# A fused two-block network on one core: five reorderings between TensorE's panels and the engines that feed them

## The chip, the core and the metric

One NeuronCore of a Trainium2 chip runs the whole program. The metric is the device time of one execution in microseconds (us); the median of three runs is quoted. Five engines work side by side and meet only at semaphores: PE (TensorE, matrix products into PSUM), DVE (VectorE), ACT (ScalarE), POOL (GpSimd) and SP (SyncE, which here only issues DMAs).

## The reference, cut to what matters

The input is 1024 tokens of 1024 features. Two blocks are computed, all in float32.

```
block 1:  h = rmsnorm(x, norm_mix)
          z = short_conv(h @ w_in + b_in)          # 3 x 1024 features, width 3 along tokens
          x0, x1, v = split(z);  s = v * x1
          g = filter(sin(sin(sin(feat@w1..)@w2..)@w3..) @ w_out) * decay, normalised
          x = x + (irfft(rfft(s) * rfft(g)) + s*skip) * x0 @ w_out + b_out
          x = x + (silu(n @ w_gate) * (n @ w_up)) @ w_down,   n = rmsnorm(x, norm_ffn)
          x = rmsnorm(x, norm_final)
block 2:  hx = rmsnorm(x)*(1+scale)+shift, the same for 256 context tokens
          4 heads of bidirectional gated linear attention, gated, @ w_branch_a
          multi-scale pooling, gated, @ w_branch_b
          x = x + gate * ((sigmoid(gA)*yA + sigmoid(gB)*yB) @ w_out)
          return rmsnorm(x)
```

## The kernel before, in words

**Layout.** Activations lie features on partitions, tokens along the row: a tile is 128 features by 1024 tokens, eight tiles (KT = 8) make an activation. X holds the residual, H and A hold operands split in two: `H[:, 0]` is a rounded high part, `H[:, 1]` the remainder (`lo`). Weights come as 181 panels of 1024 x 128, 512 KB each.

**A panel.** SP loads panel n into `wraw[n % 2]` once the split of panel n - 2 is done. POOL casts it to `whi` and subtracts to get `wlo` (`pair`, L1191 and L1193) once PE has finished panel n - 2 (`panel_done`), and counts `split_made`. PE (`panel_mm`, L1248) then does for each of eight k tiles `whi*hi`, `whi*lo`, `wlo*hi`, each in two matmuls of 512 tokens: 48 matmuls. A result of [128, 1024] fills one of four PSUM slots; jobs take the slots in turn and `free` waits for the evacuation of the job four back. The weights' split therefore runs one panel ahead of PE at most.

**A norm.** ACT squares eight tiles (`square`), DVE adds them up (`add_square`, L1938), PE sums over partitions (`norm_sums`, L1270), DVE and ACT make the reciprocal root (ACT Ln and Exp, L1568 and L1569, then a Newton step on DVE, `newton`), PE spreads it back over partitions (`norm_spread`, L1279). Every multiplication by PSUM's copy of it follows.

**The start.** Panels `zin0` to `zin3` project the first two pairs of signal tiles; the norm's factor R1 is applied behind the projection (`z_tile`, L2035, `s_conv`), so PE can begin on `H[:, 1, k]` as soon as DVE made it (`gained_lo`, L2005). `mlp0`, `mlp1`, `mlp2` are the three layers of the filter's network, each followed by a range reduction on DVE (`argument`) and a sine on ACT. `ztap` follows: twelve more panels with the filter's taps between them. The order of jobs is the table PHASES.

**First output projection (`wout`).** Its first two panels are taken in turns, since their operand tiles arrive one by one.

**Last down projection (`down2`).** DVE, per tile: adds PSUM to X (L2262), adds two squares from ACT (L1938, two accumulators), then makes the remainder of the gained tile (L2268). PE follows with panel `lrx`, k 0 to 4, then `norm_sums` over both accumulators, then k 5 to 7, then `norm_spread`.

**Heads.** DVE and ACT run head 0 written out and heads 1 to 3 in a loop (`heads_dve`, `heads_act`). After it the eight attention tiles are split into A in the order O_ORDER = 0, 4, 2, 3, 7, 6, 1, 5 (ACT L1852, DVE L2322), each from its buffer or reloaded from DRAM, and `mixa` begins on each as it is made. Between the fourth and fifth tile ACT waits for the last store of the gate and issues four loads of the stored gates (L1861).

**The close.** After `mixb`, ACT issues eight loads of the saved residual (L1918) into XN, a buffer that lies on A; DVE scales them (L2384). `wout2` is eight panels; behind each, DVE adds into XN (L2393), ACT squares, DVE adds up. Then `norm4`: sums, root, spread, eight multiplications of [128, 1024] (L1968), each tile stored by ACT (L1923).

```
            panel_jobs("wout2", 2, H, ready=(m_lo, 0))
            norm_sums("norm4", (TT[2], n4, KT + 2))
            norm_spread("norm4", n4, nr)
```

Of the kernel before, what the change touches and what calls it, by code (L numbers as in the profile page):

```python
# [18 lines left out]
F32 = mybir.dt.float32  # L19
# [98 lines left out]
def ztap_aux(*job):  # L118
# [4 lines left out]
PHASES = [("mlp0", 1, 0), ("zin0", 1, 1), ("norm1", 1, 0), ("zin1", 1, 1), ("mlp1", 1, 0), ("zin2", 1, 1),  # L123
          ("mlp2", 1, 0), ("zin3", 1, 1), ("ztap", len(ZTAP), len(ZPANELS)), ("sfwd", len(SFWD), X0_SFWD),
# [15 lines left out]
for _j in range(6):  # L140
# [3 lines left out]
           ("pool", 24, 16), ("gb", 8, 8), ("mixb", 8, 8), ("normf", 1, 0), ("wout2", 8, 8), ("norm4", 1, 0)]  # L144
J0, N0, A0 = {}, {}, {}
_j = _n_ = 0
for _name, _jobs, _pan in PHASES:
# [4 lines left out]
NPANELS = NSPLIT + GROUPS  # L152
# [6 lines left out]
       "norm3s": 1, "normc": 1, "lrx": 1, "heads": HA * HEADS, "pool": 8, "norm4": 1}  # L159
# [31 lines left out]
def program(nc, d, out):  # L191

    ctx = ExitStack()
    with ctx:
# [64 lines left out]
        zp = at("zp", [P, T + 2], RT)  # L259
        R1 = at("R1", [P, T], RT + 4128)  # L260
# [54 lines left out]
        XN = at("XN", [P, KT, T], RA)  # L315
# [337 lines left out]
        def heads_act(act, h, ch, first=False):  # L653
# [114 lines left out]
            A_(nr[:, 0:8], nr[:, 0:8], ACT.Exp, scale=-0.5).then_inc(o_r0, 1)  # L768
            gate_a(1)
# [9 lines left out]
        def heads_dve(dve, h, ch, first=False):  # L779
# [153 lines left out]
            V_.tensor_tensor(r, r, q, ALU.mult).then_inc(o_r, 1)  # L933
            dve.wait_ge(o_rb, h + 1)
# [17 lines left out]
        def _(sp):  # L952
# [3 lines left out]
            def panel(n, s):  # L956

                sp.dma_start(wraw[:, s, :, :], d["panels"][ds(n, 1), :, :].rearrange("a p (k m) -> (a p) k m", k=8)
                             ).then_inc(raw_in[s], 16)

            panel(0, 0)
            sp.dma_start(vec[:, :], d["vec"]).then_inc(vec_in, 16)
            xv = d["xT"].rearrange("(k p) t -> p k t", p=P)
            for k in range(4):
                sp.dma_start(X[:, 2 * k:2 * k + 2, :], xv[:, 2 * k:2 * k + 2, :]).then_inc(x_in[k], 16)
# [155 lines left out]
            sp.wait_ge(panel_done, N0["up2"])  # L1121
            sp.dma_start(CX[:, :, :], d["ctxT"].rearrange("(k p) t -> p k t", p=P)).then_inc(cx_in, 16)
# [49 lines left out]
            panels(n + 1, NSPLIT)  # L1172
# [54 lines left out]
        def _(pe):  # L1227
# [67 lines left out]
            def project(phase, u, ready=None):  # L1295
                n = N0[phase] + u
                pe.wait_ge(split_made, n + 1)
                free(phase, u)
                panel_mm(ps[slot(phase, u)], n % 2, H, T, 8, ready).then_inc(panel_done, 1)

            project("zin0", 0, (n1.lo, 0))
            pe.wait_ge(const_in, 16)
            norm_sums("norm1", (TT[2], n1, KT + 2))
            project("zin1", 0)
            norm_spread("norm1", n1, nr)
            pe.wait_ge(filt_in, 208)
            mlp("mlp1", 0, fw2, fh, (sin_made, 1))
            project("zin2", 0)
            mlp("mlp2", 0, fw3, fh, (sin_made, 2))
            project("zin3", 0)  # L1310
            def tap_values(m):
                o = ztap_job("value", m)
                free("ztap", o)
                for c in range(2):
# [1256 lines left out]
```

## Time and profile before

| | before |
|---|---|
| median of 3 runs | 2433.01 us (2432.05 to 2435.51) |
| profiled execution, its own time | 2434.14 us |
| its span, first to last instruction | 2432.3 us |
| mean granted TensorE clock | 0.987 of full |
| PE busy | 2364.2 us, 97% |
| DVE / ACT / POOL busy | 1111.7 / 610.6 / 658.3 us |
| DMA | 211.66 MB, mean 87 GB/s |

The profile is of one execution. PE's busy time is that of its pipelined matmuls, and a matmul at half clock counts as busy for twice as long, so 97% is not all useful work. A small f32 matmul shows as two records. The idle time in brackets at the end of a timeline row is that engine's, with what ended it.

### The profile page before, as it was taken

How to read it: one execution, taken by the hardware profiler on the slowest of the kernel's cores; microseconds unless marked ns; L12 is line 12 of the kernel's file. 1: busy time of each engine (PE TensorE's matmuls, PEld its weight loads, DVE VectorE, ACT ScalarE, POOL GpSimd, SP SyncE). 2: the span in 40 equal slices, each digit the busy share in tenths (PEclk: the TensorE clock that was granted, in tenths of full speed). 3: DMA queues.
4: the chain of work that ended last, by engine and by line, in shares of the span. 5: the costliest groups of instructions: out<-in, count | busy, mean ns of one | idle time of the engine just before them, and what ended most of it. 6: DMA issues, size and time to landing. Idle time of an engine off the chain costs nothing.

```text
span 2432.3 us, 29258 instructions
## 1 busy us (share of the span) xinstructions
PE 2364.2 (97%) x11724; PEld 1905.9 (78%) x11724; DVE 1111.7 (46%) x1141; ACT 610.6 (25%) x679; POOL 658.3 (27%) x380
## 2 busy tenths in 40 slices
PE   7999999899999999999998999999999999999996
PEld 5666773478888888888887988888897877778885
DVE  6756445542762165313366826372732134400543
ACT  4333323512110001002133636362622011111101
POOL 2212210233333333323342212212222333322321
PEclk9999999999999999999998999999999999999998
DMA  4133239512221222112112102120215211112231
GB/s 156 51 122 123 82 138 353 206 44 78 95 91 47 87 78 103 44 42 78 43 61 112 43 26 64 36 69 26 78 34 190 98 66 57 57 44 78 89 118 69
DMA packets 77549, 211.66 MB, mean 87 GB/s; under 512 B 24214, under 2 KB 28120, under 8 KB 77210
## 3 DMA queue, kind: packets, MB, share of 16 engines
q1 hardware_dynamic: 64794, 172.72, 20.7%
q10 hardware_dynamic: 8288, 29.36, 3.2%
q0 software_dynamic: 4384, 8.40, 1.1%
q8 instruction: 61, 1.00, 0.2%
q14 instruction: 22, 0.18, 0.0%
HBM read 165.36 MB, written 40.37 MB: 85 GB/s over the span
## 4 chain that ended last, share of the span: by engine, by line
PE 75%; DVE 3%; ACT 1%; issue 1%; DVEq 0%; POOL 0%; ACTq 0%; POOLq 0%
PE ps L1248 63%; PE ps L555 5%; DVE T L1938 1%; PE ps L1543 1%; PE ps L602 1%; PE ps L623 1%; PE ps L584 1%; PE ps L621 1%; PE ps L622 1%; PE ps L1270 1%; DVE X L2262 0%; DVE XN L1968 0%; PE ps L1279 0%; PE ps L512 0%; ACT T L1802 0%
## 5 line engine op out<-in xcount | busy, mean ns | idle before, releaser
L1248 PE MATMUL ps<-H,whi 128*128 128x512 f32 x4000 | 1084.9, 393 | 13.0 <-DVE H L2005 10.0
L1248 PEld LDWEIGHTS ps<-H,whi 128*128 128x128 f32 x4000 | 752.3, 189 | 188.6 <-issue 25.2
L1248 PE MATMUL ps<-H,wlo 128*128 128x512 f32 x2000 | 618.8, 391 | 0.0
L1191 POOL CAST whi<-wraw 128x1024 fp32r<-128x1024 f32 x174 | 183.3, 1053 | 1565.7 <-PE ps L1248 831.6
L1193 POOL TENSOR_TENSOR wlo<-wraw,whi 128x1024 fp32r<-128x1024 f32 x178 | 452.2, 2541 | 47.0 <-ACT whi L698 33.1
L1248 PEld LDWEIGHTS ps<-H,wlo 128*128 128x128 f32 x2000 | 377.3, 189 | 79.3
L1248 PE MATMUL ps<-A,whi 128*128 128x512 f32 x1472 | 396.0, 391 | 7.5 <-DVE A L2322 4.9
L1248 PEld LDWEIGHTS ps<-A,whi 128*128 128x128 f32 x1472 | 277.4, 189 | 66.1 <-issue 5.3
L1248 PE MATMUL ps<-A,wlo 128*128 128x512 f32 x736 | 227.5, 390 | 0.0
L1248 PEld LDWEIGHTS ps<-A,wlo 128*128 128x128 f32 x736 | 138.8, 189 | 29.0
L2178 DVE TENSOR_TENSOR T<-ps,T 128x1024 f32<-128x1024 f32 x22 | 26.9, 1224 | 155.8 <-PE ps L1248 155.8
L2262 DVE TENSOR_TENSOR X<-ps,X 128x1024 f32 x24 | 29.3, 1223 | 143.1 <-PE ps L1248 142.7
L1767 ACT ACTIVATE A<-T 128x1024 f32 (+1 forms) x22 | 23.3, 1061 | 232.8 <-DVE T L2181 232.8
L2181 DVE TENSOR_TENSOR T<-T,T 128x1024 f32<-128x1024 f32 x22 | 73.6, 3345 | 2.5 <-ACT T L1764 1.4
L2198 DVE CUSTOM_DVE_ANT_0 T<-mw,crep 128x1024 f32<-128x1024 f32 x48 | 72.6, 1513 | 2.8 <-ACT crep L1781 0.7
L1938 DVE TENSOR_TENSOR T<-T,T 128x1024 f32<-128x1024 f32 x40 | 61.4, 1534 | 23.1 <-ACT T L1753 11.5
L555 PE MATMUL ps<-whi,H 128*128 128x256 f32 x512 | 64.4, 284 | 1.8 <-ACT whi L698 1.8
L555 PEld LDWEIGHTS ps<-whi,H 128*128 128x128 f32 x512 | 62.5, 192 | 2.6 <-issue 2.1
L2370 DVE TENSOR_TENSOR T<-X,ps 128x1024 f32<-128x1024 f32 x8 | 9.8, 1221 | 119.6 <-PE ps L1248 119.6
L1764 ACT ACTIVATE T<-T 128x1024 f32<-128x1024 f32 x22 | 23.3, 1061 | 158.8 <-DVE T L2176 158.8
L2034 DVE TENSOR_SCALAR zp<-cst,vec 128x2 f32<-128x2 f32 x24 | 8.7, 362 | 108.9 <-PE ps L1248 105.3
L925 DVE TENSOR_TENSOR T<-T,T 128x1024 f32<-128x1024 f32 x4 | 4.9, 1225 | 102.6 <-ACT T L753 102.6
(345 smaller groups left out, 2343.6 us busy)
## 6 DMA issues: line engine op xcount, KB each, us to landing
wraw<-in_panels SPq DMA_DIRECT2D x181, 512.0 KB, 3.5
mw<-in_modp SPq DMA_DIRECT2D x24, 512.0 KB, 3.5
g<-gsp SPq DMA_DIRECT2D x16, 512.0 KB, 3.7
gr<-g SPq DMA_DIRECT2D x16, 512.0 KB, 9.4
bs<-s SPq DMA_DIRECT2D x16, 512.0 KB, 9.5
YB<-yi POOLq DMA_DIRECT2D x14, 512.0 KB, 8.9
X<-in_xT SPq DMA_DIRECT2D x4, 1024.0 KB, 9.8
s<-sa SPq DMA_DIRECT2D x8, 512.0 KB, 2.6
```

The source lines that it names most:

```text
L555: last = mm(p(u)[:, t * DV:(t + 1) * DV], operand(act, a, k, (t0 + t) * P, P), w[:, :, k, :], start=(k == 0 and a == 0 and w is whi), stop ...
L584: last = mm(chunk(p(14 + dr), c), chunk(KD[dr], c), chunk(QD[dr], c), start=True, stop=True)
L602: last = mm(p(u)[:, (c % 4) * DV:(c % 4 + 1) * DV], KDT[dr][:, c, :], V[:, c, :], start=True, stop=True)
L621: mm(o, V[:, c, e * P:(e + 1) * P], chunk(SCO[0], c), start=True, stop=False)
L1191: nc.gpsimd.tensor_copy(whi[:, s, :, :], wraw[:, s, :, :]).then_inc(hi_made, 1)
L1193: nc.gpsimd.tensor_tensor(wlo[:, s, :, :], wraw[:, s, :, :], whi[:, s, :, :].bitcast(F32), ALU.subtract).then_inc(split_made, 1)
L1248: last = mm(p[:, c * step:(c + 1) * step], w[:, ws, k, :], operand(act, a, k, c * step, step), start=(q == 0 and w is whi and a == 0), sto ...
L1938: V_.tensor_tensor(acc, acc, tile, ALU.add).then_inc(n.acc, 1)
L2178: V_.tensor_tensor(TT[2][:, :], ps[us][:, :], TT[3][:, :], ALU.mult).then_inc(evac[us], 1)
L2181: V_.tensor_tensor(TT[2][:, :], TT[2][:, :], TT[0][:, :], ALU.mult).then_inc(ff_prod, 1)
L2198: i_ = V_.tensor_tensor_reduce(mprod[:, :], mw[f % 2][:, :], crep[:, w * D:(w + 1) * D], 1.0, 0.0, ALU.mult, ALU.add, macc[:, f % 8, w:w + 1])
L2262: V_.tensor_tensor(x, ps[slot(ph, u)][:, :], x, ALU.add).then_inc(evac[slot(ph, u)], 1)
```

## The change

Five places are rewritten; the arithmetic stays the same, save that the filter's bias is multiplied by its frequency beforehand.

1. **Start.** The vector of constants is loaded first and the first X load is cut in two. ACT makes all eight high parts before any square, and casts panel 1; DVE makes all eight remainders, then panel 1's `wlo`; POOL does only panel 0 and waits. PE takes `zin1` ahead of the norm's sums and the spread in the middle of `zin2`. The argument's multiply-add moves from DVE to ACT (`filter_layer`). Signal tiles are done in pairs with two row buffers (zp, zq). The third filter layer goes behind panel 4.
2. **wout.** Panel 0's last three k steps go together, then panel 1's.
3. **down2.** DVE's loop is written out, and the remainder of tile e - 1 goes between tile e's addition and its squares.
4. **Last head** is written out, with the splits of the first two attention tiles inside it.
5. **Close.** XN is X. Residual tiles are loaded while `mixb`'s tiles are merged. The projection's eight panels are run for tokens 0 to 511, then loaded and split again for 512 to 1023; each half has its own sums, root and spread, and the first half is finished and stored under the second's matmuls. SP stores the first half and half of the second, ACT the rest.

```diff
-PHASES = [("mlp0", 1, 0), ("zin0", 1, 1), ("norm1", 1, 0), ("zin1", 1, 1), ("mlp1", 1, 0), ("zin2", 1, 1),
-          ("mlp2", 1, 0), ("zin3", 1, 1), ("ztap", len(ZTAP), len(ZPANELS)), ("sfwd", len(SFWD), X0_SFWD),
+PHASES = [("mlp0", 1, 0), ("zin0", 1, 1), ("zin1", 1, 1), ("norm1", 1, 0), ("zin2", 1, 1), ("mlp1", 1, 0),
+          ("zin3", 1, 1), ("mlp2", 1, 0), ("ztap", len(ZTAP), len(ZPANELS)), ("sfwd", len(SFWD), X0_SFWD),
...
+CLOSING = [("woa", _u, 0, _u) for _u in range(8)] + [("wob", _u, 1, _u) for _u in range(2)]
+CLOSING += [("woc", _u, 1, 2 + _u) for _u in range(6)]
...
-        XN = at("XN", [P, KT, T], RA)
+        XN = X
...
# heads_act, last head, ahead of gate_a(1)
+            if last:
+                for q in range(2):
+                    act.wait_ge(on_in[q], 16)
...
+                    A_(A[:, 0, O_ORDER[q], :], TT[q][:, :], ACT.Copy).then_inc(za_hi, 1)
+                for q in range(2):
+                    act.wait_ge(za_lo, q + 1)
+                    act.dma_start(TT[q][:, :], ond[O_ORDER[6 + q], :, :]).then_inc(on_in[q], 16)
...
# SP
+            sp.dma_start(vec[:, :], d["vec"]).then_inc(vec_in, 16)
             panel(0, 0)
-            sp.dma_start(vec[:, :], d["vec"]).then_inc(vec_in, 16)
-            for k in range(4):
+            for k in range(2):
+                sp.dma_start(X[:, k, :], xv[:, k, :]).then_inc((cx_in, x_in[0])[k], 16)
+            for k in range(1, 4):
                 sp.dma_start(X[:, 2 * k:2 * k + 2, :], xv[:, 2 * k:2 * k + 2, :]).then_inc(x_in[k], 16)
...
-            panels(n + 1, NSPLIT)
+            panels(n + 1, NSPLIT - KT)
+            for n in range(NSPLIT - KT, NSPLIT):
+                sp.wait_ge(split_made, n - 1)
+                panel(n, n % 2, n - KT)
+            for k in range(KT):
+                sp.wait_ge(n4.h, k + 1)
+                sp.dma_start(out[k * P:(k + 1) * P, 0:TH], XN[:, k, 0:TH]).then_inc(out_st, 16)
...
# PE
             project("zin0", 0, (n1.lo, 0))
             pe.wait_ge(const_in, 16)
+            project("zin1", 0)
             norm_sums("norm1", (TT[2], n1, KT + 2))
-            project("zin1", 0)
+            project("zin2", 0, part=range(KT - 4))
             norm_spread("norm1", n1, nr)
+            project("zin2", 0, part=range(KT - 4, KT))
             pe.wait_ge(filt_in, 208)
             mlp("mlp1", 0, fw2, fh, (sin_made, 1))
-            project("zin2", 0)
-            mlp("mlp2", 0, fw3, fh, (sin_made, 2))
             project("zin3", 0)
...
-            for part in (range(KT - 3), range(KT - 3, KT - 2), range(KT - 2, KT - 1), range(KT - 1, KT)):
+            for part in (range(KT - 3), range(KT - 3, KT)):
                 for u in range(2):
                     output(u, part)
...
-            panel_jobs("wout2", 2, H, ready=(m_lo, 0))
-            norm_sums("norm4", (TT[2], n4, KT + 2))
-            norm_spread("norm4", n4, nr)
+            closing(*CLOSING[0], range(KT - 1))
+            closing(*CLOSING[1], range(2))
+            closing(*CLOSING[0], range(KT - 1, KT))
+            closing(*CLOSING[1], range(2, KT))
+            for j in CLOSING[2:10]:
+                closing(*j)
+            half_sums("norm4", 0)
+            for j in CLOSING[10:12]:
+                closing(*j)
+            half_spread("norm4", 0)
+            for j in CLOSING[12:]:
+                closing(*j)
+            half_sums("norm5", 1)
+            half_spread("norm5", 1)
...
# ACT, start
             for k in range(KT):
-                act.wait_ge(x_in[k // 2], 16)
+                act.wait_ge(x_in[k // 2] if k else cx_in, 16)
                 gained_hi(n1, X[:, k, :], H[:, 0, k, :], vcol("norm_mix", k))
+            act.wait_ge(raw_in[1], 16)
+            act.wait_ge(hi_made, 1)
+            A_(whi[:, 1, :, :], wraw[:, 1, :, :], ACT.Copy).then_inc(hi_made, 1)
...
+                if last:
+                    for e in range(KT):
+                        down_out(e, e // 4, e % 4)
+                        if e:
+                            gx_low(e - 1)
+                        add_square(nf1, e, TT[2][:, :], TT[0][:, :], 1)
+                        add_square(n3, e, TT[3][:, :], TT[1][:, :], 1)
+                    gx_low(KT - 1)
...
# DVE, close
+            for j in CLOSING[:10]:
+                if j[2] == 0:
+                    residual_tile(j[3])
+                half_out(*j)
+            half_rstd("norm4", 0)
+            for j in CLOSING[10:12]:
+                half_out(*j)
+            dve.wait_ge(evac[slot("norm4", 0)], turn("norm4", 0) + 1)
             for k in range(KT):
...
+                half_tile(k, 0, TT[3])
+                if k % 3 == 2:
+                    half_out(*CLOSING[12 + k // 3])
+            for j in CLOSING[14:]:
+                half_out(*j)
+            half_rstd("norm5", 1)
+            dve.wait_ge(n4.rb, 2)
+            for k in range(KT):
+                half_tile(k, 1, ps[slot("norm5", 0)])
```

In the new closing, `closing(phase, u, h, e)` is one half panel: 8 k tiles by three matmuls of 512 tokens, 24 in all. `half_out` adds [128, 512] from PSUM into XN, waits for ACT's square of it and adds that up; `residual_tile` scales a whole residual tile; `half_tile` is the last multiplication of 512 tokens.

DVE at the very start, before (H is the operand pair, T_68 the sum of squares, T_66 and T_67 ACT's squares):

```order
L2005 SCALAR_TENSOR_TENSOR H<-X,vec,H 128x1024
L1938 TENSOR_TENSOR T_68<-T_68,T_66 128x1024
L2005 SCALAR_TENSOR_TENSOR H<-X,vec,H 128x1024
L1938 TENSOR_TENSOR T_68<-T_68,T_67 128x1024
L2005 SCALAR_TENSOR_TENSOR H<-X,vec,H 128x1024
```

and in the changed kernel, where the five small constants' instructions stand ahead of these:

```order
L2133 SCALAR_TENSOR_TENSOR H<-X,vec,H 128x1024 x8
L2151 TENSOR_TENSOR wlo<-wraw,whi 128x1024
L2064 TENSOR_TENSOR T_68<-T_68,T_66 128x1024
L2064 TENSOR_TENSOR T_68<-T_68,T_67 128x1024
L2064 TENSOR_TENSOR T_68<-T_68,T_66 128x1024
```

The remainders, which PE waits for, have moved ahead of all additions, which only the norm's sums wait for.

DVE in `down2`, one tile before (in a loop of four per trip):

```order
L2262 ISA
L2262 TENSOR_TENSOR X<-ps,X 128x1024
L1938 TENSOR_TENSOR T_68<-T_68,T_66 128x1024
L1939 REGISTER_ALU
L1938 TENSOR_TENSOR T_69<-T_69,T_67 128x1024
L2267 REGISTER_ALU
L2268 ISA
L2268 SCALAR_TENSOR_TENSOR H<-X,gfm,H 128x1024
```

and the last two tiles of the changed kernel:

```order
L2401 TENSOR_TENSOR X<-ps,X 128x1024
L2406 SCALAR_TENSOR_TENSOR H<-X,gfm,H 128x1024
L2064 TENSOR_TENSOR T_68<-T_68,T_66 128x1024
L2064 TENSOR_TENSOR T_69<-T_69,T_67 128x1024
L2406 SCALAR_TENSOR_TENSOR H<-X,gfm,H 128x1024
```

The remainder H of the tile before now stands between the addition into X and the sums of squares, where DVE had nothing to do until ACT's squares came.

PE at the end of the program, before (whi and wlo are the weight parts, T_68 the sums, nr the roots):

```order
L1248 MATMUL ps<-H,whi 128x512 x4
L1248 MATMUL ps<-H,wlo 128x512 x2
L1256 REGISTER_ALU
L1256 COMPARE_AND_BRANCH
L1270 MATMUL ps<-cst,T_68 128x1 x8
L1279 MATMUL ps<-cst,nr 128x128 x8
```

and in the changed kernel:

```order
L1600 MATMUL ps<-H,whi 128x512 x2
L1600 MATMUL ps<-H,wlo 128x512
L1600 MATMUL ps<-H,whi 128x512 x2
L1600 MATMUL ps<-H,wlo 128x512
L1609 MATMUL ps<-cst,T_68 128x1 x4
L1616 MATMUL ps<-cst,nr 128x128 x4
```

The last sums and spread have half their length; the other half of both now stands inside the projection.

## Rows read from the trace of the kernel before

**Rows 1.** The page, busy time, share of the span and instructions by engine.
```profile
PE 2364.2 (97%) x11724; PEld 1905.9 (78%) x11724; DVE 1111.7 (46%) x1141; ACT 610.6 (25%) x679; POOL 658.3 (27%) x380
```
**Rows 2.** Waits of PE: engine line waited for: us in total, times, longest.
```profile
PE ps L1270 <- DVE T L1938: 10.3, 2, 6.0
PE ps L1248 <- DVE H L2005: 10.0, 5, 5.2
PE ps L1467 <- DMA YB<-yi: 5.9, 1, 5.9
```
**Rows 3.** Timeline of the start: start us, us, engine line op, [idle before <-releaser].
```profile
5.55 1.04 POOL L1179 CAST whi<-wraw 128x1024 fp32r<-128x1024 f32 x1 [5.10 <-DMA wraw<-in_panels]
...
9.40 1.28 ACT L1582 ACT_TABLE_LOAD   x1 [9.40 <-DMA X<-in_xT]
...
13.40 2.04 PE L1248 MATMUL ps<-H,whi 128*128 128x512 f32 x4 [5.24 <-DVE H L2005]
...
18.10 2.10 POOL L1179 CAST whi<-wraw 128x1024 fp32r<-128x1024 f32 x1 [9.09 <-DMA wraw<-in_panels]
...
21.20 3.41 DVE L1938 TENSOR_TENSOR T<-T,T 128x1024 f32<-128x1024 f32 x1
...
34.84 1.84 PE L1270 MATMUL ps<-cst,T 128*128 128x1 f32 x16
...
49.35 1.88 PE L1287 MATMUL ps<-fh,fw 128*128 128x512 f32 x4
...
90.64 1.07 PE L1248 MATMUL ps<-H,whi 128*128 128x512 f32 x4
```
**Rows 4.** Chain that ended last, the stretch of the last projection.
```profile
2317.65 87.09 PE ps L1248 x384
```
**Rows 5.** Timeline, third panel of the first output projection.
```profile
502.32 1.21 PE L1248 MATMUL ps<-A,whi 128*128 128x512 f32 x4 [2.33 <-POOL wlo L1193]
```
**Rows 6.** Timeline, last two tiles of the last down projection.
```profile
1290.58 1.22 DVE L2262 TENSOR_TENSOR X<-ps,X 128x1024 f32 x1
...
1292.51 2.40 POOL L1193 TENSOR_TENSOR wlo<-wraw,whi 128x1024 fp32r<-128x1024 f32 x1
...
1293.23 4.03 DVE L1938 TENSOR_TENSOR T<-T,T 128x1024 f32<-128x1024 f32 x2 [1.44 <-ACT T L1802]
...
1297.53 1.29 DVE L2268 SCALAR_TENSOR_TENSOR H<-X,gfm,H  x1 [0.27 <-DVE T L1938]
...
1304.01 6.96 PE L1270 MATMUL ps<-cst,T 128*128 128x1 f32 x32 [5.98 <-DVE T L1938]
...
1317.68 1.95 PE L1279 MATMUL ps<-cst,nr 128*128 128x128 f32 x16
```
**Rows 7.** Busy time by stretch: PE, PEld, DVE, ACT, POOL, PEclk, DMA share, GB/s.
```profile
1304.00:1311.00 7.00, 6.99 (x33) 7.00 (x34) 1.28 (x1) 0.66 (x1) 0.00 (x0) 0.50 0.68 281
```
**Rows 8.** Timeline between the last head and the first mixing projection.
```profile
1832.58 2.20 SPq L1171 DMA_DIRECT2D T<-ond  x4
...
1850.29 2.04 PE L1248 MATMUL ps<-A,whi 128*128 128x512 f32 x4 [4.87 <-DVE A L2322]
...
1851.75 2.87 ACTq L1861 DMA_DIRECT2D X<-gad  x4
...
1854.67 1.06 ACT L1852 ACTIVATE A<-KT 128x1024 fp32r<-128x1024 f32 x1 [3.03 <-issue]
```
**Rows 9.** Timeline of the tail, from DVE's last addition into XN.
```profile
2404.98 1.28 DVE L2393 SCALAR_TENSOR_TENSOR XN<-ps,mod,XN 128x1024 f32 x1 [6.94 <-PE ps L1248]
...
2409.06 3.54 PE L1270 MATMUL ps<-cst,T 128*128 128x1 f32 x16 [4.34 <-DVE T L1938]
...
2415.43 3.75 PE L1279 MATMUL ps<-cst,nr 128*128 128x128 f32 x16 [2.83 <-DVE nr L1947]
2419.22 9.62 DVE L1968 SCALAR_TENSOR_TENSOR XN<-XN,vec,ps 128x1024 f32<-128x1024 f32 x8 [3.85 <-PE ps L1279]
```
**Rows 10.** The page's DMA issues: xcount, KB each, median us from issue to landing.
```profile
wraw<-in_panels SPq DMA_DIRECT2D x181, 512.0 KB, 3.5
```

More of the change, by code:

```diff
@@ L151 @@
 NSPLIT = _n_
[L152 removed]
+NPANELS = NSPLIT - KT + GROUPS
 V_PANEL = N0["heads"] + 3
@@ L777, in gate_dve, with heads_dve @@
                                     ).then_inc(evac[slot("heads", 0)], 1)
-        def heads_dve(dve, h, ch, first=False):
+        def heads_dve(dve, h, ch, first=False, last=False):
             V_ = nc.vector
@@ L1550, in _, with closing, half_sums, half_spread @@
             norm_spread("normf", nf1, nr[:, 8:16])
-            panel_jobs("wout2", 2, H, ready=(m_lo, 0))
-            norm_sums("norm4", (TT[2], n4, KT + 2))
-            norm_spread("norm4", n4, nr)
+            def closing(phase, u, h, e, part=range(KT)):
+                n, p = N0[phase] + u, ps[slot(phase, u)]
+                if part[0] == 0:
+                    pe.wait_ge(split_made, n + 1)
+                    free(phase, u)
+                for k in part:
+                    if h == 0:
+                        pe.wait_ge(m_lo, k + 1)
+                    for w, a in ((whi, 0), (whi, 1), (wlo, 0)):
+                        last = mm(p[:, 0:TH], w[:, n % 2, k, :], H[:, a, k, h * TH:(h + 1) * TH],
+                                  start=(k == 0 and w is whi and a == 0), stop=(k == KT - 1 and w is wlo))
+                if part[-1] == KT - 1:
+                    last.then_inc(panel_done, 1)
+            def half_sums(phase, h):
+                free(phase, 0)
+                pe.wait_ge(n4.acc, KT * (h + 1) + 2)
+                for c in range(TH // P):
+                    last = mm(ps[slot(phase, 0)][:, c:c + 1], chunk(TT[2], h * TH // P + c), ones[:, 0:1],
+                              start=True, stop=True)
+                last.then_inc(aux_done, 1)
+            def half_spread(phase, h):
+                pe.wait_ge(n4.r, h + 1)
+                for c in range(TH // P):
+                    last = mm(chunk(ps[slot(phase, 0)], c), nr[:, 4 * h + c:4 * h + c + 1].to_broadcast([P, P]), ident,
+                              start=True, stop=True)
+                last.then_inc(n4.rb, 1)
+            closing(*CLOSING[0], range(KT - 1))
[12 more added lines that the diff above has]
+            half_spread("norm5", 1)
         @block.scalar
```

275 lines of the change are left out of this document (182 added, 93 removed).

## The prediction

> **What bounds the kernel now.** I read the page first: PE is busy for 97% of the span [rows 1], and every weight panel of 48 matmuls costs 87.09/8 = 10.89 us at full clock, 0.227 us a matmul [rows 4]. A gain can only come from time in which PE is idle or runs slowly, so I then listed PE's waits [rows 2]. The long ones are few: norm sums waiting for DVE (10.3 us), the first projections waiting for DVE's remainders (10.0), one wait for a DMA in the spectral stage (5.9), and the first mixing projection waiting 4.87 for DVE [rows 8]. To them I add what PE's idle time costs behind it. Beside a gap of 5.98 us the 32 records of the norm sums take 6.96 us, and the granted clock of that stretch is 0.50, that is 1.2 instead of 2.4 GHz [rows 6, 7]; the 16 records of the first norm sums, run without a gap, take 1.84 us [rows 3], so 32 should take 3.7. Last I read the timeline at the five places of the change. The sums below are against the profiled span of 2432.3 us. Its own time was 2434.14, 1.1 above the median of the runs.
>
> **Start.** PE begins its first panel at 13.40 at half clock (2.04 us for four matmuls against 1.07) and reaches panel 5 at 90.64 [rows 3]. In the new order I build this up.
> - The first tile of X: before, POOL got panel 0 at 5.55 and ACT got 1 MB of X at 9.40 [rows 3]; now a tile of half a MB comes first and should land about half way, at 7.5 to 8. ACT's copy is 1.1 us, DVE's remainder 1.3 (as its sister in [rows 6]), so PE begins near 10.5; panel 0's split is done by 9.
> - ACT and DVE now spend one instruction of 1.1 to 1.3 us a tile instead of two, and POOL's subtraction of panel 1, which stretched a DVE addition to 3.41 us [rows 3], is gone from this stretch. X and panel 1 are all landed by 18.10 [rows 3], so the last remainder is made near 21. PE, with two steps at half clock (2.5 us extra), is the slower one and ends `zin0` at 24.
> - `zin1` to 34.9. Its `wlo` is made by DVE at 22. The eight additions follow at 1.25 us, one of them held 2.4 us by POOL's next split: ready at 35, just in time. I book no wait.
> - From there work only: sums 1.8, `zin2` 10.9, spread 1.95 [rows 6] in its middle, `mlp1` 1.9 [rows 3], `zin3` 10.9, panel 4 10.9, `mlp2` 1.9. The root (DVE 0.2 + ACT 1.7 + DVE 2.2) lies under four k steps of 5.4 us. DVE's argument and sine chain, some 6 us a layer, lies under whole panels; without that cover it would cost its 6 us.
> - Panel 5 begins at 75.2: **-15.4 us**. Bounds: -10 if the sums come 5 us late at the hand-over, -18 if PE's clock rises a step earlier and X comes at 7.
>
> **wout.** PE waits 2.33 us for the third panel's split [rows 5], since its two buffers come free together at the end of a pair taken in turns. Now the first comes free three k steps (4.1 us) before the second, more than POOL's split of 3.5. **-2.2 us**, bounds 0 and -2.4.
>
> **down2.** DVE's turn of a tile is 1.22 (addition), 1.44 idle until ACT's first square, 4.03 for two additions that need 2.45 (POOL's subtraction at 1292.51 stands in the way), 0.27, then 1.29 (remainder): 8.15 us [rows 6]. PE's panel here has six k tiles, 8.17 us, so DVE never catches up: it begins tile 6 at 1290.58, when PE is 0.3 us from the end of panel 7, a whole tile or 7.8 us late. The change puts the 1.29 us into the idle 1.44. A turn becomes 6.7: over seven tiles that is 10 us, more than the 7.8, so DVE ends at PE's heels. The last panel ends at 1290.9, the squares are summed by 1298, and PE, which has five k steps of `lrx` until 1297.9, goes on. Saved: the gap of 6, 3.3 of the sums and 2.5 of the last three k steps, all run at half clock before [rows 6, 7]. The spread stood at 1317.68 and comes at 1306. **-11.6 us**. Bounds: -4 if DVE is still 4 us late and the clock falls all the same, -12.5.
>
> What the row shows about the lock: 4.03 for 2.45 ended 1.1 us after POOL's subtraction ended, and such a DVE instruction has two inputs in SBUF. The Trainium skill (SBUF — State Buffer, Who interferes with whom) says that DVE with two SBUF inputs and GpSimd exclude each other for a whole instruction, whichever began first; the trace agrees. It speaks against this change: the moved remainder has two SBUF inputs and falls just where POOL splits, once DVE has caught up. By the rule a turn would be 7.3 rather than 6.7 us and this term -11 instead of -11.6.
>
> **Last head.** PE waits 4.87 us, then runs two steps at half clock (2.5 us more) [rows 8]. The tiles' reload is issued at 1832.58 and lands within 5 us, so the first two can be split by 1840, and PE goes on at 1845.45. But the third needs the last head's products, whose high part ACT makes from 1847.2: its remainder is ready near 1850.2, a gap of 2.1. The fifth stands behind four gate loads of 2.87 us that ACT issues (before, it was copied at 1854.67 [rows 8]); with two copies less ahead of them I get 1852.5 and a remainder at 1854.9, a second gap of 1.9. The first `mixa` panel then ends at 1860.4 instead of 1863.9. DVE's two extra instructions fit between its newton step and the spread, where it waited 3.7 us. **-3.5 us**, bounds -1 (half clock after the gaps) and -7.
>
> **Close.** Tokens in halves leave the projection at 384 matmuls of 512 tokens, 87.1 us. Inside come half the sums and half the spread, 0.9 + 1.0 at full clock: +2.0. POOL now splits 16 panels, 3.5 us in every 5.44. The tail before, from the last matmul to the end, is 27.6 us [rows 9]: 4.35 until the sums, 3.54 of them, 2.83 for the root, 3.75 for the spread, 9.62 for eight tiles and 3.4 for the last store. Three instructions at half width take some 1.8 us off the first (2.6 left), the sums halve to 1.8, the root stays 2.8, the spread halves to 1.9, the eight multiplications to 5.35 (0.67 each: half of 1.07 plus 0.13 fixed), the last store to 3.2. Sum 17.6 with gaps. The residual is loaded earlier than before; DVE had caught up on it long before the end, so that is worth nothing. **-8.0 us** net, bounds -3 and -9.5. A DMA's fixed cost is given by the Trainium skill (DMA: Bandwidth & Descriptors, setup and completion) as about 2 us whatever its size; by it the halved store is an estimate of 2.6, and the term would be 0.6 better.
>
> **Sum:** -15.4 - 2.2 - 11.6 - 3.5 - 8.0 = -40.7 on 2432.3, so a span of 2391.6 and against the median 2433.0 a time of **2392 us**. Nothing between the places looks tied to absolute time: DMAs are issued by semaphores of the program, so each later stage should shift whole.
>
> **Rivals.**
> - **A: only half of start and down2.** The additions come 3 us late at the hand-over, DVE stays 4 us behind in `down2`. For it: both margins are under 1 us in my account. Against it: both accounts already hold a full lock wait of 2.4 or 1.6 us. Price +3 and +7.6: 2403.
> - **B: the start's gain is eaten later.** If the filter's or the signal's DRAM round trips set the pace behind the panels, 15 us vanish there: 2407. For it: PE does wait 5.9 us for a DMA there [rows 2]. Against it: that is one wait, for a transfer whose input PE itself makes just before.
> - **C: the close is bound by the weight lane.** A half panel gives load and split 5.44 us of PE's time. A load lands in 3.5 us [rows 10] and is issued a panel ahead, so the split is what counts: 0.3 + 1.0 + 2.4 = 3.7 from `panel_done` to `split_made` [rows 3, 6]. A DVE instruction with two SBUF inputs that begins ahead of each of POOL's two adds 1.2 apiece: 6.1. At 6.1 PE waits 0.7 in each of 16: 2403. If the waits bring the clock down to 1.2 GHz, as they did elsewhere [rows 7], a half panel takes 10.9: 16 x 5.44 = +87, so 2479, **slower than before**. The whole forecast gain, 41/16 = 2.6 us a half panel, is used up from 8.0 us on. For it: POOL at 64% of the stretch and DVE with two such instructions a tile. Against: gaps of 2.33 us and less did not lower the clock in [rows 5].
> - **D: the change doesn't do what it says.** The order printed shows it does; only the gains of the last head could be hidden by the later tiles: 2395, inside the range.
>
> **How the numbers follow.** My forecast (2384 to 2399) 0.70; A 0.15; B 0.06; C at 6.1 us 0.05, C with the clock down 0.01; better than 2384 0.03. The range 2383 to 2404 holds the forecast, its bounds in part and A. A measurement of this kernel tells 0.2%, 5 us, from nothing. Faster by over that 0.97, within it 0.01, slower 0.02.
>
> **What would show it.** Right: panel 5 begins near 75; the sums in `down2` take 3.7 us for 32 records with a gap under 1 us; the first mixing panel ends about 15 us after the last head's last panel with two gaps near 2; last matmul to end under 19 us and no PE wait for `wlo` in the close. Wrong: a gap over 2 us ahead of the first norm's sums, half clock in the close, or PE waiting for DMA longer than before in the spectral stage.

## The result and the profile after

The changed kernel takes 2410.61 us, the median of four runs (2409.66 to 2412.07); the kernel before took 2434.15 beside it (2432.05 to 2435.51). The ratio is 0.9904, 95% interval 0.9891 to 0.9917. It is 23.5 us faster, where 41 were forecast; the time lies outside the range of 2383 to 2404. The profiled span is 2409.2 us.

The page of the changed kernel, busy time by engine (answers to [rows 1]), and PE's waits (engine line waited for: us in total, times, longest; answer to [rows 2]):

```profile
PE 2359.0 (98%) x11724; PEld 1903.3 (79%) x11724; DVE 1150.3 (48%) x1168; ACT 625.6 (26%) x700; POOL 693.8 (29%) x394
```
```profile
PE ps L1281 <- DVE zp L2167: 7.0, 1, 7.0
PE ps L1506 <- DMA YB<-yi: 5.6, 1, 5.6
PE ps L1320 <- DMA fw<-in_fw: 4.3, 1, 4.3
PE ps L1303 <- DVE T L2064: 4.1, 1, 4.1
PE ps L1281 <- DVE H L2133: 4.1, 1, 4.1
```

The first line is new in this place and size: panel 4 waits for DVE to take `zin2` out of PSUM (before, PE waited for such an evacuation once, 1.4 us, ahead of `zin2`). The fourth is the gap at the norm sums that end `down2`, 4.1 instead of 5.98. The timeline shows both, PE and DVE (start us, us, engine line op, [idle before <-releaser]); the first rows answer to [rows 3], the later ones to [rows 6]:

```profile
12.14 2.05 PE L1281 MATMUL ps<-H,whi 128*128 128x512 f32 x4 [4.07 <-DVE H L2133]
...
62.47 4.46 DVE L2127 SCALAR_TENSOR_TENSOR fa<-fu,fa 128x1024 f32<-128x1024 f32 x3
66.97 2.72 DVE L2129 TENSOR_SCALAR fu<-fa 128x1024 f32<-128x1024 f32 x1
69.60 0.22 DVE L2166 TENSOR_SCALAR zp<-cst,vec 128x2 f32<-128x2 f32 x1
69.73 1.21 DVE L2167 TENSOR_TENSOR zp<-ps,R 128x1024 f32<-128x1024 f32 x1
...
71.09 2.04 PE L1281 MATMUL ps<-H,whi 128*128 128x512 f32 x4 [6.99 <-DVE zp L2167]
...
1237.88 1.22 DVE L2401 TENSOR_TENSOR X<-ps,X 128x1024 f32<-128x1024 f32 x1
...
1273.96 1.23 DVE L2401 TENSOR_TENSOR X<-ps,X 128x1024 f32<-128x1024 f32 x1
1275.22 1.28 DVE L2406 SCALAR_TENSOR_TENSOR H<-X,gfm,H 128x1024 fp32r<-128x1024 f32 x1
1276.16 1.25 POOL L1224 CAST whi<-wraw 128x1024 fp32r<-128x1024 f32 x1 [3.31 <-PE ps L1281]
1276.56 5.27 DVE L2064 TENSOR_TENSOR T<-T,T 128x1024 f32<-128x1024 f32 x2
1277.49 3.26 POOL L1226 TENSOR_TENSOR wlo<-wraw,whi 128x1024 fp32r<-128x1024 f32 x1
1281.86 1.23 DVE L2401 TENSOR_TENSOR X<-ps,X 128x1024 f32<-128x1024 f32 x1
...
1295.03 6.96 PE L1303 MATMUL ps<-cst,T 128*128 128x1 f32 x32 [4.08 <-DVE T L2064]
...
1307.38 1.95 PE L1312 MATMUL ps<-cst,nr 128*128 128x128 f32 x16
```

Panel 5 begins at 85.67, 5.0 us earlier than before and not 15.4. In `down2` a turn of DVE is 1281.86 - 1273.96 = 7.90 us, not 6.7. The spread stands at 1307.38, which is 10.3 earlier; DVE reads the last up panel out of PSUM at 1217.85 instead of 1224.95, so 7.1 of it were gained before `down2` began. The sums still run at half clock, as in [rows 7]; one row of busy time by stretch (PE, PEld, DVE, ACT, POOL, clock, DMA share, GB/s):

```profile
1295.00:1302.00 7.00, 6.97 (x33) 7.00 (x34) 1.20 (x1) 0.74 (x1) 0.00 (x0) 0.50 0.71 293
```

The mixing projection and the tail, which answer to [rows 8] and [rows 9], came close to the forecast:

```profile
1839.01 1.19 PE L1281 MATMUL ps<-A,whi 128*128 128x512 f32 x4 [2.25 <-DVE A L2477]
1842.40 1.19 PE L1281 MATMUL ps<-A,whi 128*128 128x512 f32 x4 [0.37 <-DVE A L2477]
...
2393.95 1.83 PE L1609 MATMUL ps<-cst,T 128*128 128x1 f32 x8 [2.39 <-DVE T L2551]
...
2398.66 2.08 PE L1616 MATMUL ps<-cst,nr 128*128 128x128 f32 x8 [2.87 <-DVE nr L2562]
...
2400.78 5.36 DVE L2566 SCALAR_TENSOR_TENSOR X<-X,vec,ps 128x512 f32<-128x512 f32 x8 [2.17 <-PE ps L1616]
```

So two terms failed, the start and `down2`. The experiments ask why, and what each part is worth.

### The profile page after: what moved, and what is told of

The parts are those of the page before. It is cut to its first block, busy times and chain, and to the rows that moved or that the text cites. A ratio compares the mean times of both kernels' runs of the same rounds, so it can differ in the third digit from the quotient of the medians.

```text
span 2409.2 us, 29188 instructions
## 1 busy us (share of the span) xinstructions
PE 2359.0 (98%) x11724; PEld 1903.3 (79%) x11724; DVE 1150.3 (48%) x1168; ACT 625.6 (26%) x700; POOL 693.8 (29%) x394
## 4 chain that ended last, share of the span: by engine, by line
PE 74%; DVE 4%; ACT 1%; issue 1%; POOL 0%; ACTq 0%; DMA 0%; DVEq 0%; POOLq 0%
PE ps L1281 59%; PE ps L560 5%; PE ps L1600 3%; DVE T L2064 1%; PE ps L1582 1%; PE ps L607 1%; PE ps L627 1%; PE ps L589 1%; PE ps L628 1%; PE ps L626 1%; DVE T L2437 0%; DVE X L2401 0%; DVE H L2442 0%; PE ps L1303 0%; ACT T L1901 0%
## 5 line engine op out<-in xcount | busy, mean ns | idle before, releaser
L1281 PEld LDWEIGHTS ps<-H,whi 128*128 128x128 f32 x3744 | 703.9, 189 | 174.5 <-issue 29.4
L1224 POOL CAST whi<-wraw 128x1024 fp32r<-128x1024 f32 x182 | 197.3, 1084 | 1539.0 <-PE ps L1281 817.1
L1281 PE MATMUL ps<-H,wlo 128*128 128x512 f32 x1872 | 578.9, 391 | 0.0
L1226 POOL TENSOR_TENSOR wlo<-wraw,whi 128x1024 fp32r<-128x1024 f32 x186 | 478.7, 2574 | 48.4 <-ACT whi L703 33.8
L1281 PEld LDWEIGHTS ps<-H,wlo 128*128 128x128 f32 x1872 | 353.1, 189 | 74.4
L2401 DVE TENSOR_TENSOR X<-ps,X 128x1024 f32 (+1 forms) x24 | 29.4, 1225 | 143.1 <-PE ps L1281 142.7
L2322 DVE TENSOR_TENSOR T<-T,T 128x1024 f32<-128x1024 f32 x22 | 73.6, 3347 | 2.5 <-ACT T L1863 1.4
L2064 DVE TENSOR_TENSOR T<-T,T 128x1024 f32<-128x1024 f32 x32 | 58.8, 1837 | 2.3 <-ACT T L1901 1.5
```

The costliest lines, as they stand in the source:

```text
L1281: last = mm(p[:, c * step:(c + 1) * step], w[:, ws, k, :], operand(act, a, k, c * step, step), start=(q == 0 and w is whi and a == 0), sto ...
L2064: V_.tensor_tensor(acc, acc, tile, ALU.add).then_inc(n.acc, 1)
L2322: V_.tensor_tensor(TT[2][:, :], TT[2][:, :], TT[0][:, :], ALU.mult).then_inc(ff_prod, 1)
L2401: V_.tensor_tensor(x, ps[slot(ph, u)][:, :], x, ALU.add).then_inc(evac[slot(ph, u)], 1)
```

## The experiments

All are compared with the kernel before on the same chip (2433.1 to 2434.5 us). The intervals reach some 4 us to either side. A difference to the changed kernel is one of two medians taken on different chips and is no surer than that, so for small parts I also use the distance between two places inside one profile.

### The start: order or lock?

**e1_zin2_early.** DVE evacuates `zin2` ahead of `argument(1)`:

```
-            for i in range(2):
-                first_z(2 * i)
+            first_z(0)
+            for i in range(2):
                 first_z(2 * i + 1)
...
                 if i == 0:
+                    first_z(2)
                     argument_turns(1)
                     argument_rest(1)
```

> The changed kernel with one edit: DVE takes zin2's panel out of PSUM ahead of argument(1), not behind it. Theory (order on DVE): panel 4 waits 7.0 us for that evacuation only because argument(1), 8.7 us, stands ahead of it. The evacuation then comes near 61.2 instead of 69.6, before zin3's panel ends at 63.5; the wait and the two k steps at half clock behind it go, 7.0 + 2.5 us: panel 5 begins at 76.2 instead of 85.67, and the whole takes 2401. Rival (the signal rows' chain itself is late, whatever the order): argument(1) now comes 1.4 us later, sine(1) with it, and mlp2 behind panel 4 takes over the wait; then PE waits 5 us or more at mlp2 and the time is 2407 or above.

Measured 2412.18 us (2408.43 to 2413.33), ratio 0.9905 [0.9887, 0.9923]: nothing gained. PE's wait for `zin2` is gone from the list, and another stands in its place, one step further than the rival had put it (timeline of e1, PE):

```profile
94.69 3.69 PE L1355 MATMUL ps<-wtap,hb 64*64 64x512 f32 x16 [7.54 <-ACT hb L1742]
```

The taps wait 7.5 us for the last filter sine. In the changed kernel they begin at 97.09, but at full clock (1.95 us for 16 matmuls); here they begin 2.4 us earlier and run at half clock (3.69), which eats most of it. My theory fell as stated: not the place of one evacuation was late, but DVE's whole chain. It is busy almost without a gap from the norm's root to the last `argument`, and whatever PE asks for at its end comes late.

**e2_start_no_sub.** POOL's subtraction of panels 2 to 5 on two columns only, which leaves out most of their low parts. For these panels `pair` is replaced by a function that ends so:

```
+            def bare(i):
...
+                    nc.gpsimd.tensor_copy(whi[:, s, :, :], wraw[:, s, :, :]).then_inc(hi_made, 1)
...
+                    nc.gpsimd.tensor_tensor(wlo[:, s, 0, 0:2], wraw[:, s, 0, 0:2], whi[:, s, 0, 0:2].bitcast(F32),
+                                            ALU.subtract).then_inc(split_made, 1)
```

> The changed kernel, where POOL's subtraction for panels 2 to 5 is cut to two columns (the low parts of these four panels are then mostly left out). Theory (order on DVE, lock only stretches it): DVE's stretched instructions (3.30 for a convolution, 4.46 and 2.72 in argument(1), 2.35 in the turns) fall back to 1.3 each, some 7 us of the chain, and the evacuation of zin2 comes near 62.5, so that the wait of 7.0 goes to under 1. If the lock has no part in it, the evacuation stays at 69.6 and the wait at 7.0. If half of it stays, both share the cause.

Measured 2402.85 us (one run), 7.8 less than the changed kernel. The same instructions on DVE as above, with no long subtraction on POOL beside them:

```profile
59.20 3.74 DVE L2139 SCALAR_TENSOR_TENSOR fa<-fu,fa 128x1024 f32<-128x1024 f32 x3
62.98 0.69 DVE L2141 TENSOR_SCALAR fu<-fa 128x1024 f32<-128x1024 f32 x1
63.59 0.22 DVE L2178 TENSOR_SCALAR zp<-cst,vec 128x2 f32<-128x2 f32 x1
63.72 1.22 DVE L2179 TENSOR_TENSOR zp<-ps,R 128x1024 f32<-128x1024 f32 x1
```

3.74 instead of 4.46, 0.69 instead of 2.72, three instructions ahead of them shorter too (0.68 for 2.35, 1.29 for 1.77, 1.94 for 3.30), and the evacuation at 63.72 instead of 69.73. PE's wait falls from 7.0 to 1.2 and the taps begin at 88.81, 8.3 us earlier. So DVE's chain sets the start, and some 6 us of it are time in which POOL's subtractions hold DVE.

**e5_argument2_early.** If DVE's chain is the bound, what PE needs soonest must come first. To e1 this adds:

```
                 for h in range(2):
+                    if i and h:
+                        argument_turns(2)
+                        argument_rest(2)
                     s_conv(2 * i + h, i, h, (zp, zq)[h])
...
```

It takes the same two calls out of their later place, and on ACT it puts the last sine ahead of panel 4's `middle`.

> As e1_zin2_early, and argument(2) comes ahead of the second half of signal rows 1 on DVE, with the last filter sine ahead of the fifth panel's convolution on ACT. e1 showed that the wait only changed its place: PE then stood 7.5 us at the taps for the last filter sine, since DVE is busy from 38 to 94 without a gap. Theory (DVE's order still has slack to give: what PE waits for must come first, the convolutions can come later): the last sine is ready near 88, the taps begin there instead of 97.1, panel 6 waits 1 to 2 us for the evacuation of panel 4, and the whole takes 2403. Rival (DVE's work up to the taps is the bound in any order, as both waits of 7 suggest): the wait comes back at panel 6 with 5 us or more, and the time stays at 2410.

Measured 2406.80 us (2404.57 to 2407.55), ratio 0.9887 [0.9870, 0.9903]: 3.8 us better than the changed kernel by the medians. No run of the one reaches a run of the other, though the two intervals overlap. The profile is of its fastest execution (2404.57). The taps begin at 86.08, 11 us earlier, with no wait, but panel 6 pays (timeline of e5, DVE and PE):

```profile
89.65 1.00 DVE L2165 TENSOR_SCALAR zp<-cst,vec 128x2 f32<-128x2 f32 x1
90.56 1.21 DVE L2166 TENSOR_TENSOR zp<-ps,R 128x1024 f32<-128x1024 f32 x1
...
91.92 1.16 PE L1281 MATMUL ps<-H,whi 128*128 128x512 f32 x4 [3.90 <-DVE zp L2166]
```

Theory and rival each hold in part: the order gives 4 us, and 3.9 come back as a wait for DVE one panel on.

### down2: a long turn, or a late start?

**e3_context_early.** DVE enters `down2` late: its first addition stands at 1237.88, 11.7 us after PE's first panel there ended (1218.01 + 8.17). Ahead of it stand sixteen instructions on the context's tiles, 10 us. This edit moves them, and PE's spread for them, one pair of up panels earlier:

```
-UPS[-1] = [("up2", 1), ("up2b", FPARTS[-1] // 2 - 1)]
+UPS[-1] = [("up2", 1), ("up2b", 1), ("up2c", FPARTS[-1] // 2 - 2)]
...
```

> The changed kernel, where the context norm's spread on PE and its sixteen instructions on DVE, 10 us, come one pair of up panels earlier, into a stretch where DVE waits 3.4 and 9.7 us in every 21.8. Theory (DVE starts down2 late and a turn of 7.9 cannot pay it back): DVE's first tile of down2 begins near 1227.5 instead of 1237.9, every turn stays under PE's 8.17, the sums wait less than 0.5 us instead of 4.1, their 32 records take 3.7 instead of 7.0, the spread comes at 1298.7 instead of 1307.4, and the whole takes 2402. Rival (the turn is what counts; the lock of DVE and POOL grows until DVE is again a tile late): the sums still wait over 2 us and the time is over 2407. Third (the context tiles delay the up pairs): PE waits over 2 us for the up evacuations and gives back what is gained.

Measured 2402.84 us (2401.90 to 2404.39), ratio 0.9870 [0.9852, 0.9888], 7.8 us better than the changed kernel. The theory holds up to the sums (timeline of e3, DVE and PE):

```profile
1218.43 1.22 DVE L2319 TENSOR_TENSOR T<-ps,T 128x1024 f32<-128x1024 f32 x1 [9.59 <-PE ps L1281]
...
1276.38 1.22 DVE L2401 TENSOR_TENSOR X<-ps,X 128x1024 f32<-128x1024 f32 x1 [1.11 <-PE ps L1281]
1277.63 3.41 DVE L2406 SCALAR_TENSOR_TENSOR H<-X,gfm,H 128x1024 fp32r<-128x1024 f32 x1
1280.96 2.47 DVE L2064 TENSOR_TENSOR T<-T,T 128x1024 f32<-128x1024 f32 x2
1284.54 1.23 DVE L2401 TENSOR_TENSOR X<-ps,X 128x1024 f32<-128x1024 f32 x1 [1.10 <-PE ps L1281]
...
1291.74 3.70 PE L1303 MATMUL ps<-cst,T 128*128 128x1 f32 x32 [0.51 <-DVE T L2064]
1295.30 2.02 PE L1281 MATMUL ps<-H,whi 128*128 128x512 f32 x4
...
1301.09 1.95 PE L1312 MATMUL ps<-cst,nr 128*128 128x128 f32 x16
```

Now DVE waits 1.1 us for PE in each turn, so its own work is 7.05 us: near the 7.3 that the lock rule gave. The 2.1 us that POOL costs fall on the moved remainder (3.41 against 1.28 without it). The sums wait 0.5 and run at full clock. Behind them the clock falls: the next step takes 2.02 us at a granted clock of 0.51 (1.2 GHz), the one after it 1.47, and the spread comes at 1301.09, not at 1298.7. PE's wait on the up pairs' evacuations is 0.5 in all: the third case did not come.

**e4_down2_no_sub.** POOL's subtraction of the eight panels split during `down2` on two columns only, as in e2 (most of their low parts are left out).

> The changed kernel, where POOL's subtraction for the panels split during down2 is cut to two columns (the low parts of eight panels are then mostly left out). Theory (POOL's subtraction is what stretches the additions): the two additions of a tile take 2.5 us instead of 5.26, a turn that is late takes 5.2 us instead of 7.89, DVE catches up by the third or fourth tile, the wait of 4.1 at the sums goes and the spread comes near 1299. Rival (DVE waits for ACT's squares): the additions stay near 5 us and the turn near 7.9.

Measured 2402.11 us (one run), 8.5 less than the changed kernel. The two additions take 2.48 us, a turn that is late takes 5.1 (1244.76 to 1249.88), DVE has caught up by tile 4, where it waits 2.29 us for PE, the sums run without a wait (3.63 us) and the spread stands at 1297.59. ACT's squares are not what makes a turn long.

**e9_undo_down2.** The changed kernel with DVE's loop over `down2` as it was.

> The changed kernel with DVE's loop of down2 as before (additions, then the same tile's remainder). The trace's shift says that this part is worth 3.2 us: 2413.8; the prediction's term of 11.6 would give 2422. The turn should be 8.15 again and the gap at the sums near 6.

Measured 2412.79 us (2410.62 to 2415.36), 2.2 above the changed kernel, with a gap of 5.98 at the sums. From DVE's first addition to the spread it takes 71.97 us (1237.13 to 1309.10), the changed kernel 69.50: this part is worth 2.2 by the medians, where the runs of the two kernels overlap, and 2.5 by the profiles, 2.8 when counted from DVE's reading of the last up panel (92.3 and 89.5). The turn was 8.15 only for the last three; the first four took 6.6 to 7.7, and so they did in the kernel before.

**e10_before_context.** The move of e3 alone, on the kernel before.

> The kernel before, with only the context norm's spread and tiles one pair of up panels earlier, and DVE's loop of down2 untouched. Theory (the late start makes DVE late, not the order inside a tile): a turn of 8.15 stays under PE's 8.17, so DVE begins each tile at PE's heels, the gap of 6 at the sums goes, and the time is 2434 - 9 = 2425 without the changed loop. Rival (the turn's length counts, a tile out of turn is needed): the gap stays over 3 us and the time is over 2429.

Measured 2422.71 us (2421.90 to 2427.80), ratio 0.9962 [0.9947, 0.9977]: 10.4 us faster than before by the medians and 9 by the ratio, with the old loop (timeline of e10, DVE and PE):

```profile
1227.29 1.22 DVE L2178 TENSOR_TENSOR T<-ps,T 128x1024 f32<-128x1024 f32 x1 [9.59 <-PE ps L1248]
...
1285.28 1.22 DVE L2262 TENSOR_TENSOR X<-ps,X 128x1024 f32 x1 [0.73 <-PE ps L1248]
1287.95 3.22 DVE L1938 TENSOR_TENSOR T<-T,T 128x1024 f32<-128x1024 f32 x2 [1.45 <-ACT T L1802]
1291.44 1.28 DVE L2268 SCALAR_TENSOR_TENSOR H<-X,gfm,H  x1 [0.27 <-DVE T L1938]
1293.44 1.23 DVE L2262 TENSOR_TENSOR X<-ps,X 128x1024 f32 x1 [0.72 <-PE ps L1248]
...
1299.93 3.63 PE L1270 MATMUL ps<-cst,T 128*128 128x1 f32 x32
1303.42 1.19 PE L1248 MATMUL ps<-H,whi 128*128 128x512 f32 x4
...
1307.64 1.95 PE L1279 MATMUL ps<-cst,nr 128*128 128x128 f32 x16
```

Even the old turn waits for PE (0.72) once DVE starts on time, and no gap is left at the sums. The turn of 8.15 in [rows 6] was itself a sign of lateness: the additions take 4.03 when DVE is a tile behind and meets the subtraction there, 3.22 when it is at PE's heels. The lateness, not the order inside a tile, cost the 9 to 10 us, and the change worked on the order.

The two profiles say more. From DVE's reading of the last up panel, for which it waits for PE in both, to the spread it takes 1307.64 - 1227.29 = 80.35 us with the old loop (e10) and 1301.09 - 1218.43 = 82.66 with the changed one (e3); e11 and e12 below, with the changed loop too, take 82.7 and 84.3. So once DVE is on time the changed order costs 2 to 4 us here, by these profiles (one for each kernel). It puts a remainder, held by POOL to 3.40 us, ahead of the last tile's additions, and these are what the sums wait for: they end 7.05 us after the last addition into X begins, against 5.88 in the old loop. PE then waits 0.5 us and runs its next steps partly at half clock, where e10 has no wait and full clock (1.19). The changed kernel with the early context and the old loop was not run.

### The other parts

**e6_undo_start, e7_undo_head, e8_undo_close.** The changed kernel with one part each as it was before.

> The changed kernel with the start as before (first tile of X with its pair, additions and remainders in turns, signal rows one by one, third filter layer ahead of zin3); the rest as changed. The trace's shift says that this part is worth 5.0 us: 2415.6. The prediction's term of 15.4 would give 2426.

> The changed kernel with the last head as before (in the loop; its first two mixing tiles split after it). The trace's shift says 4.3 to 4.5 us: 2415. The prediction's term of 3.5: 2414.

> The changed kernel with the last projection over whole rows, one norm and the eight tiles and stores at the end, as before. The trace's shift says 7.2 us: 2418; the prediction's term of 8.0: 2418.6. If the gain of this part came from something earlier than the last projection, the undone kernel would differ from the changed one ahead of it too.

- e6: 2415.77 us (2413.98 to 2418.50), the start is worth 5.2. Its profile is of its slowest execution, in which ACT got the first of X at 11.37 instead of the 9.40 of [rows 3], and is not used for this size.
- e7: 2413.95 us (2412.47 to 2415.59), the last head 3.3. From the last head's spread to the end of the span it is 585.6 us against 582.6: 3.0. A little less than the shift in the trace had said.
- e8: 2416.98 us (2415.65 to 2418.55), the close 6.4. From the spread of `normf` to the end of the span it is 115.9 against 109.4: 6.5. All of it lies inside the last projection and its tail.

With `wout`'s 2.5 from the trace (its third panel has no wait left; `wout` begins 4.45 us earlier and that panel 6.94) the parts sum to 5.2 + 2.5 + 2.3 + 3.2 + 6.5 = 19.7 of the 23.5 us. The rest is within the noise: the taps begin between 95.85 and 97.83 in six profiles with the changed start, and at 86.08 and 87.91 in e5 and e12. The two profiles themselves, before and changed, differ by 7.1 us ahead of `down2`, 3.2 more at its spread, 1.1 more at the last head's spread, 4.5 at the spread of `normf` and 7.2 at the end, 23.1 in all. The 1.1 are no gain of the change: one wait of PE for ACT's `LRT`, between `down2` and the last head, is 1.6 us in the profile before and 0.5 in the changed kernel's, and it takes either value with the same code around it (1.6 in e1, 0.5 in e3).

### Both repairs together

**e11_best.** e3 and e5, and DVE's clearing of `gacc` moved ahead of the signal rows.

> The changed kernel with e3_context_early and e5_argument2_early together, and the clearing of gacc moved ahead of the signal rows, where DVE waits 2.1 us for R1 (in e5 it stood, 0.9 us and a wait, in front of the evacuation that panel 6 waited 3.9 us for). From the runs: 2410.6 - 7.8 (e3) - 3.8 (e5) = 2399, and 1 to 2 us less for the clearing: 2397.5. If the two parts share their gain, it comes out over 2401.

Measured 2399.75 us (2397.72 to 2401.34), ratio 0.9864 [0.9846, 0.9882]. It beats both kernels, but the moved clearing gave nothing. The 0.9 us in front of panel 4's evacuation was filled at once (timeline of e11, DVE, POOL and PE):

```profile
87.84 2.10 DVE L2183 TENSOR_TENSOR S<-ca,cb__99 128x1024 f32<-128x1024 f32 x1
88.94 3.20 POOL L1226 TENSOR_TENSOR wlo<-wraw,whi 128x1024 fp32r<-128x1024 f32 x1
89.98 2.19 DVE L2166 TENSOR_SCALAR zp<-cst,vec 128x2 f32<-128x2 f32 x1
92.08 1.21 DVE L2167 TENSOR_TENSOR zp<-ps,R 128x1024 f32<-128x1024 f32 x1
93.44 2.04 PE L1281 MATMUL ps<-H,whi 128*128 128x512 f32 x4 [3.89 <-DVE zp L2167]
```

An instruction on two columns, 0.23 us elsewhere, takes 2.19 here and ends with POOL's subtraction.

**e12_best_again.** The same with the clearing left in its place.

> e3_context_early and e5_argument2_early together, with the clearing of gacc left where the changed kernel has it. In e11_best the clearing, moved ahead, made DVE's whole chain later, and the two-column instruction ahead of panel 4's evacuation then met POOL's subtraction and took 2.19 us instead of 1.00: panel 6 began at 93.4 instead of 91.9, and another wait of 1.9 came at 111.6. Theory (these two are all that e11 lost): panel 6 begins near 92, no wait at 111.6, 3 us less than e11: 2397. Rival (e5 and e3 share part of their gain): 2399 or above, as e11.

Measured 2401.85 us (2399.34 to 2404.02), ratio 0.9865 [0.9848, 0.9881]: the same as e11. There is no wait at 111.6, as expected, but panel 6 begins at 93.75, after the same wait of 3.90, since PE began its first panel 0.6 us later (12.35 and 11.79) and the first three k steps there took 2.04, 1.91 and 1.52 us against 2.04, 1.27 and 1.07 in e5. My account of e11's loss from one pair of profiles was wrong: the place of the clearing makes no difference that can be measured. Against the ratios of e3 (0.9870) and e5 (0.9887) the sum of the two gains would be 0.985; the intervals do not tell 0.9865 from it.

## Why the prediction was wrong

- **Start: -15.4 forecast, -5.0 to -5.2 measured.** The step that failed is "DVE's argument and sine chain lies under whole panels". I had costed `argument` at 6 us by itself and had not laid DVE's own queue out in time: evacuations, four convolution steps, a product and `argument(1)` follow each other, stretched by POOL's subtractions, and the evacuation that frees a PSUM slot stands at their end, at 69.73. Panel 5 was to begin at 75.2 and began at 85.67. Of these 10.5 us, 1.7 were there before panel 4 (ACT got the first tile of X at 8.96 and not by 8, and PE began at 12.14 and not 10.5), 7.0 are the wait, and 1.8 are left of 2.4 for the half clock behind it, since `mlp2` took PE 0.6 less than booked. e1 shows that moving the one evacuation only moves the wait, e2 that the chain's length decides. The bound of -10 allowed for late sums at the hand-over, but for no other late thing; the sums were not late (they follow `zin1` at 36.74 without a wait).
- **down2: -11.6 forecast, -2.2 to -3.2 measured.** The step that failed is "A turn becomes 6.7". It came to 7.90, since the two additions grew from 4.03 to 5.27. The lock rule had given 7.3, and e3 shows 7.05 for a DVE at PE's heels. But I priced the lock for a DVE that is on time, while it starts 11.7 us late; then each turn holds one whole subtraction between its two additions. The old turn was misread too: 8.15 is the length of the last three only; the first four, which [rows 6] do not show, took 6.6 to 7.7. At 7.9 against PE's 8.17 it recovers 5.3 us in seven turns, the first two being shorter, and 6.4 are left. "Bounds -4" was near, and its reason, DVE still 4 us late and the clock falling all the same, is what the trace shows.
- Neither term asked **where the lateness comes from**. [Rows 6] show a DVE one tile behind; the question "since when" leads to the context's tiles and to 9 to 10 us (e10), three to five times what the change took. With that repaired, the change in the order of a tile is a loss (80.35 against 82.66 us).
- **Last head: -3.5 forecast, -3.0 to -4.5 measured.** The first gap is 2.25 (2.1 forecast), the second 0.37 and not 1.9. The clock stayed up: 1.19 us for four matmuls instead of 2.04.
- **wout: -2.2 forecast, -2.5 measured.**
- **Close: -8.0 forecast, -6.4 to -7.2 measured.** The tail from the last matmul is 17.6 us as forecast: 2.39, 1.83, 2.87, 2.08 and 5.36, and 3.1 from the last tile to the end. The estimate that followed from the Trainium skill (DMA: Bandwidth & Descriptors, Anatomy of one DMA — SWDGE (gpsimd) path, the row on setup and completion, which is given for DMAs issued by GpSimd) had been 2.6 for this last piece: the 3.1 of this store, issued by ACT, is nearer to my 3.2. Inside the projection PE waits 0.5 us once for `wlo`, and rival C did not come.
- **Rivals.** A had the right places and too low a price: it gave start and `down2` 10.6 us less, and they came out some 19 less. Its reason for `down2`, a DVE that stays late, came true; its reason for the start, late additions at the hand-over, did not. B did not come: the start's shift is 5.0 us at panel 5 and 4.45 where `wout` begins. The sign and the account of the places were right. The range was too narrow: both large terms came out below their own lower bounds (10 and 4), and these two bounds alone, added up with the other three terms as forecast, already give 2405, outside the range of 2383 to 2404.

## What to carry to other kernels

When PE's waits are few, read the queue of the engine that it waits for backwards to its last idle time: lateness that began earlier is repaid at the difference of two turns, and it is cheaper to move what made it. Once it is gone, price the reordering again. Before a gain is booked as "lies under whole panels", lay every instruction of the covering engine end to end, in its order and at the durations of its row, with one wait on the other engine's lock for each meeting; then ask which PSUM slot comes free last. A term that ends a wait also needs a second sum: what the engine stands at next, and at which clock.

## What was not expected of the hardware

- The opening says that the engines meet only at semaphores; DVE and POOL also meet at the lock, and what a meeting costs depends on the order of DVE's instructions and on how late DVE is. The same subtraction costs a `down2` turn of the old loop 0.7 us on time (e10, 3.22 for 2.48) and 1.55 a tile late ([rows 6], 4.03), and a turn of the changed loop 2.1 on time (e3, 3.41 for 1.28) and 2.8 late (changed kernel, 5.27 for 2.48). POOL pays as well: its subtraction takes 3.26 in the late turn printed above, 2.40 in [rows 6].
- A DVE instruction on two columns with one input in SBUF is held as long as a large one: 2.19 us against 0.23 (e11). An instruction that reads PSUM and one tile of SBUF was not held: the first addition of `down2` in the changed kernel takes 1.22 us at 1237.88, while POOL's subtraction runs from 1236.47 to 1238.87 and takes its usual 2.40. That agrees with the rule of the Trainium skill (SBUF — State Buffer, Who interferes with whom) that one SBUF input outside the two-port modes does not contend, and that in such a mode it does, for the whole of the other's instruction; that the small instruction ran in such a mode is inferred, not shown. In this trace its size does not matter.
- After a wait of 4.07, 3.45 or 4.02 us the first panel's start costs between one and three k steps at or near half clock (2.05, 1.91, 1.34 in the changed kernel; 2.04, 1.27, 1.07 in e5; 2.04, 1.91, 1.52 in e12), at the same work. Between e5 and e12 that is 1.4 us by the fourth step, more than half of what the smallest part of this change is worth.
